# Front of a diffusion backbone step: one 512-wide context norm, two gated-unit weight loads behind x block 2, layer-1 modulation from half step 30

## The diff under test

Jobs 4 and 5 of the front (context blocks 2048 and 2304) become one job of 512 columns with one load, one set of squares, sums and roots; its modulated result is written in two parts, since the halves belong to two tiles of `HB`. Job 5 stays as a number without load or work, so all later jobs keep their buffers. Of the four gated-unit weight blocks, the last two are issued once job 1's x block has arrived. The loads of the conv3 weights change their order and what they wait for. The layer-1 modulation products, which ride on layer 0's feed-forward, start 30 half steps in instead of 12, one per 3 half steps instead of 4.

```diff
-    jobs = [(("in", b[0]), None, (0, 0), b) for b in CONV_BLOCKS]
+    jobs = [(("in", b[0]), None, (0, 0), b) for b in LAT_BLOCKS]
+    jobs.append((("in", 2048), None, (0, 0), (2048, 0, 1024, 512, 1)))
+    jobs.append((("in", 2304), None, None, CTX_BLOCKS[1]))
...
-    IN_GAPS = (10, 8, 8, 8, 4, 4)
-
-    n_in = len(CONV_BLOCKS)
+    IN_GAPS = (10, 8, 8, 8, 4)
+
+    n_in = 6
+    n_norms_in = 5
...
+    def parts_of(no):
+
+        _, sub_layer, _, (gt, grp, lt, n, v) = jobs[no]
+        if sub_layer is None and v:
+            return [(0, 1024, 0, 256), (1, 1024, 256, 256)]
+        return [(grp, lt, 0, n)]
...
     def h_key(l, s, gt):
 
+        if (l, s) == (0, 0):
+            return "in", min(gt, 2048)
...
 # ffn(l), on TensorE and on VectorE
                 if l == 0 and gi == 0:
-                    adas.push(idle(1), 12)
+                    adas.push(idle(1), 30)
                     for ng in range(24):
-                        adas.push(ada(1, ng), 4)
+                        adas.push(ada(1, ng), 3)
...
 # TensorE, ScalarE and VectorE
-        for no in range(n_in):
+        for no in range(n_norms_in):
             side.push(norm_in(no), IN_GAPS[no])
...
         for k in range(CONV_STEPS):
-            side.drain(6 if k == 4 else k + 1)
+            side.drain(k + 1)
...
 # modulate, ScalarE (VectorE's tensor_scalar for odd c is cut in the same way)
-            act.activation(HB[grp][:, c, lt:lt + n], ntmp[c % 4][:, :n], AF.Identity, bias=B_(l, s, c, v), scale=1.0
-                           ).then_inc(*nh.inc((key, c)))
+            for g, l0, c0, m in parts_of(no):
+                act.activation(HB[g][:, c, l0:l0 + m], ntmp[c % 4][:, c0:c0 + m], AF.Identity, bias=B_(l, s, c, v), scale=1.0
+                               ).then_inc(*nh.inc((key, c)))
...
 # GpSimd
         for ci in range(4):
+            if ci == 2:
+                pool.wait_ge(*x_ld[1].at(jobs[1][0]))
             pool.dma_start(out=cw1[ci][:], in_=cw1_d[ci]).then_inc(*cw1_ld[ci].inc(0, 16))
...
+        pool.wait_ge(*nt.at((("in", 1536), 7)))
+        for ci in (2, 3):
+            pool.dma_start(out=cw2[ci][:], in_=cw2_d[ci]).then_inc(*cw2_ld[ci].inc(0, 16))
         pool.wait_ge(*nt.at((("in", 2048), 7)))
         for ci in range(2):
             pool.dma_start(out=cw2[ci][:], in_=cw2_d[ci]).then_inc(*cw2_ld[ci].inc(0, 16))
-        pool.wait_ge(*nt.at((("in", 2304), 7)))
-        for ci in range(2, 4):
-            pool.dma_start(out=cw2[ci][:], in_=cw2_d[ci]).then_inc(*cw2_ld[ci].inc(0, 16))
...
-                        while ada1[0] < 24 and hc >= (4 * (ada1[0] - 4) + 14) // 5 + 3:
+                        while ada1[0] < 24 and hc >= (3 * (ada1[0] - 4) + 32) // 5 + 3:
...
 # SyncE
         load(1)
-        for no in range(2, n_in):
-            load(no)
-            by_phase(no - 2)
+        load(2)
+        by_phase(0)
+        load(3)
+        by_phase(1)
+        load(4)
+        by_phase(2)
+        by_phase(3)
         by_phase(4)
```

More of the change, by code:

```diff
@@ L1296, in act_prog @@
         y_hist = []
-        act.wait_ge(*nhd.at((("in", 2304), 7)))
+        act.wait_ge(*nhd.at((("in", 2048), 7)))
         for n_ in range(21):
@@ L1508, in pre @@
                 dve.wait_ge(*nt.at((key, c)))
-                dve.tensor_scalar(HB[grp][:, c, lt:lt + n], ntmp[c % 4][:, :n], B_(l, s, c, v), None, ALU.add
-                                  ).then_inc(*nhd.inc((key, c)))
+                for g, l0, c0, m in parts_of(no):
+                    dve.tensor_scalar(HB[g][:, c, l0:l0 + m], ntmp[c % 4][:, c0:c0 + m], B_(l, s, c, v), None, ALU.add
+                                      ).then_inc(*nhd.inc((key, c)))
         def norm_in(no):
@@ L1668, in dve_prog @@
         dve.wait_ge(*pad0.at("p"))
-        dve.wait_ge(*nsq[1].at((("in", 2304), 6)))
+        dve.wait_ge(*nsq[1].at((("in", 2048), 6)))
         def conv3_taps(ci):
```

## What the kernel has to compute

```python
def _adaln(cvec, w, b):                      # ada_w[l]: 1024 x 6144
    return (jax.nn.silu(cvec) @ w + b).reshape(cvec.shape[0], N_MOD, D_MODEL)

for l in range(2):
    mp, ms = _adaln(c_ctx[None], ada_w[l], ada_b[l]), _adaln(c, ada_w[l], ada_b[l])
    hp = _modulate(_rmsnorm(xp, norm_pre[l, 0]), mp[:, 0], mp[:, 1])
    hs = _modulate(_rmsnorm(xs, norm_pre[l, 0]), ms[:, 0], ms[:, 1])
    # l == 0, for both streams:
    u = h @ w_in                             # 1024 -> 2560: gate_b, gate_c, xa, and the gated unit (a, s)
    z = ub[..., :512] * sigmoid(ub[..., 512:])          # gated unit, then a 31-tap convolution
    ya = gate_b * depthwise3(gate_c * xa)
    out = concat([ya, silu(layernorm(depthwise31(z)))]) @ w_out
    x = x + gate * _rmsnorm(out, norm_post[l, 0])
    # then the SwiGLU feed-forward (hidden 2816) with its own norms and modulation
```

## Baseline

| | before |
|---|---|
| time, median of 3 | 2573.45 us (2571.75 to 2883.8) |
| profiled execution, its own time | 2578.38 us |
| its span, slowest of 8 cores (core 7) | 2576.8 us (cores 2555.3 to 2576.8) |
| TensorE busy | 2365.2 us, 92% |
| ScalarE, VectorE busy | 1331.4 us (52%), 1141.0 us (44%) |
| DMA, whole span | 222.78 MB, mean 86 GB/s |
| DMA, 26 to 62 us | 7.81 MB, mean 217 GB/s |
| idle of TensorE before the layer feed-forward products (L728) | 0.0 us |
| longest TensorE waits from 400 to 1000 us | 7.2 us, one for a norm's reciprocal root; 4.5 us, three for squares |
| x load of the front, 2048 KB each (L2133) | 13.1 us median from issue to landing |
| gated-unit weight loads, 512 KB each, issued 24.6 to 26.2 us | 28.5 us to landing, the two still in flight after 26 us |

### Its profile

The page is one execution under the profiler, slowest core; times in us unless marked ns, Lnnn a source line. Parts: engine busy times, 40 slices in busy tenths (PEclk is TensorE's granted clock), DMA queues, the critical chain, the costliest instruction groups (busy, mean ns, idle before and its releaser), DMA issues.

```text
span 2576.8 us, 39108 instructions; the slowest of 8 cores (2555.3 to 2576.8 us)
## 1 busy us (share of the span) xinstructions
PE 2365.2 (92%) x13152; PEld 1182.5 (46%) x13152; DVE 1141.0 (44%) x1692; ACT 1331.4 (52%) x1836; POOL 176.0 (7%) x254
## 2 busy tenths in 40 slices
PE   1879999899999999886799999999999899999997
PEld 0345545455554554543333333333345455555544
DVE  4422537632005421556655566777557621034204
ACT  2533448441125412554689999999967611132122
POOL 1000000111000000323300000000000000000000
PEclk9889999999999999988899999999999999999999
DMA  9652443999335842541100000000145643447512
GB/s 200 131 99 41 99 91 122 199 174 171 63 62 131 160 82 58 131 113 50 37 6 1 1 1 1 1 1 1 33 123 153 171 100 57 74 98 173 116 34 98
DMA packets 106414, 222.78 MB, mean 86 GB/s; under 512 B 15856, under 2 KB 40912, under 8 KB 105840
## 3 DMA queue, kind: packets, MB, share of 16 engines
q0 software_dynamic: 28640, 109.70, 25.7%
q1 hardware_dynamic: 77584, 110.58, 13.8%
HBM read 277.94 MB, written 43.06 MB: 125 GB/s over the span
## 4 chain that ended last, share of the span: by engine, by line
PE 79%; DVE 6%; DMA 5%; ACT 4%; issue 4%; POOL 1%; SPq 1%; DVEq 0%; ACTq 0%; POOLq 0%
PE psum L728 26%; PE psum L1067 10%; PE psum L1085 9%; PE psum L746 7%; PE psum L765 7%; PE psum L703 5%; PE psum L651 2%; DMA xblk<-x 2%; PE psum L815 2%; PE psum L800 2%; PE psum L1002 1%; PE psum L826 1%; PE psum L857 1%; DMA awb<-ada_w 1%; DVE ntmp L1890 1%
## 5 line engine op out<-in xcount | busy, mean ns | idle before, releaser
L728 PE MATMUL psum<-HB,wgu 128*128 128x512 bf16 (+1 forms) x4224 | 784.3, 347 | 0.0
L1462 ACT ACTIVATE pT<-psum 128x1024 bf16<-128x1024 f32 (+1 forms) x608 | 560.5, 999 | 34.4 <-PE psum L1067 26.4
L728 PEld LDWEIGHTS psum<-HB,wgu 128*128 128x128 bf16 x4224 | 414.3, 99 | 351.7 <-issue 13.6
L1584 DVE TENSOR_TENSOR actb<-psum,tmpf 128x512 bf16<-128x512 f32 (+1 forms) x264 | 158.7, 602 | 685.4 <-PE psum L728 608.7
L1218 ACT ACTIVATE tmpf<-psum 128x512 f32<-128x512 f32 (+1 forms) x264 | 137.5, 522 | 431.3 <-PE psum L728 430.8
L1890 DVE RECIPROCAL ntmp<-psum 64x512 f32<-64x512 f32 x80 | 268.4, 3355 | 155.9 <-PE psum L1085 155.1
L746 PE MATMUL psum<-actb,wdb 128*128 128x512 bf16 (+1 forms) x1056 | 190.7, 344 | 0.7 <-DVE actb L1584 0.7
L1067 PE MATMUL psum<-QG,KG 128*128 128x512 bf16 (+1 forms) x608 | 179.4, 376 | 8.8 <-ACT pT L1462 4.9
L1085 PE MATMUL psum<-pT,VG 128*128 128x512 bf16 (+1 forms) x608 | 178.7, 376 | 4.4 <-DVE QG L1901 4.4
L1085 PE MATMUL psum<-pT,VM 128*128 128x512 bf16 (+1 forms) x608 | 177.5, 373 | 4.3 <-DVE HB L1901 4.0
L1067 PE MATMUL psum<-HB,KM 96*128 96x512 bf16 (+1 forms) x608 | 176.9, 371 | 3.5 <-issue 1.7
(11 more groups left out here) (250 smaller groups left out, 2372.7 us busy)
## 6 DMA issues: line engine op xcount, KB each, us to landing
wgu<-wgu POOLq DMA_DIRECT2D x88, 512.0 KB, 7.7
x_scr<-xblk SPq DMA_DIRECT2D x12, 2048.0 KB, 8.1
xblk<-x_scr SPq DMA_DIRECT2D x12, 2048.0 KB, 21.2
xblk<-x SPq DMA_DIRECT2D x8, 2048.0 KB, 13.1
wdb<-wdn POOLq DMA_DIRECT2D x20, 704.0 KB, 7.6
awbx<-ada_w POOLq DMA_DIRECT2D x24, 512.0 KB, 13.6
wdl<-wdn POOLq DMA_DIRECT2D x12, 704.0 KB, 12.2
awb<-ada_w POOLq DMA_DIRECT2D x16, 512.0 KB, 14.0
```

The lines of the kernel that those rows point to most:

```text
L728: i = pe.matmul(ps[b][:, :n], wgu[s][:, kc, half * 128:(half + 1) * 128], HB[gi][:, kc, lt:lt + n], start=(kc == 0), stop=(kc == 7))
L1462: act.activation(pT[u % 4][:, :, :n], psum[:, b:b + 2, :n], AF.Exp, scale=0.125 if HEADS[j][0] == "g" else 96.0 ** -0.5).then_inc(*pe_x.in ...
L1584: dve.tensor_tensor(actb[:, hc, lt:lt + n], ps[ffn_bank(l, gi).of[("u", l, hc, gt)]][:, :n], tmpf[t_i % 4][:, :n], ALU.mult).then_inc(*hid ...
```

## On the chip

The edit hardly moved the run time (+0.29%).

The changed kernel took 2583.02 us, the kernel before on the same chip 2574.68 us (medians of 13 runs each). The ratio is 1.0029, with a 95% interval of 1.0018 to 1.0039, so the change made the kernel about 7.5 us slower. The ratios here leave out runs in which the cores of a die were slowed, the medians do not. The profiled execution has a span of 2579.6 us on its slowest core, core 5.

What follows compares the result with a forecast made beforehand. TensorE should bound from 60 us, but the front waits on x blocks and norms. Merge 15 us, held-back weights 3 us, modulation 0 us sum to 18 us; allowing for later waits, 2573.5 - 17 = 2556.5 us, range 2547 to 2568 us.

Steps and rivals of the forecast that it cites:

- The merged context norm: Front, 120 to 180 us: one norm removes the last x load and TensorE's idle time behind it, net 15 us.
- the 4 us taken off: Front: TensorE waits for the remaining x load, 2 MB where 1 MB took 9.23 us; 4 us against the gain.
- The two gated-unit weight loads held back: Front: 1 MB less beside x block 2's load shortens TensorE's 18.86 us wait; up to 5 us, 3 us counted.
- The sum of the front: Front: 15 us from the merged norm and 3 us from the held-back weights, 18 us in all.
- The layer-1 modulation at 0 us: Layer 0's feed-forward: modulation moves within it, products keep their number and show no idle time; 0 us.
- The strongest rival: Held-back weights late for step 0, modulation loads delaying feed-forward weights, eating the 18 us: 2576 us; no separate chance given.

Runs made afterwards that it cites:

- the front alone: The changed kernel with the layer-1 modulation and its loads put back to half step 12 and 4-step gaps: 2560.16 us against 2576.2, ratio 0.993.

## Review

### Why the prediction was wrong

The main cause of the measured outcome is the later and denser layer-1 modulation: its weight loads slow the x load of a context block that the first feed-forward waits for. Put back alone, it turns 2583.02 us into 2560.16 us; made alone on the kernel before, it costs 0.72% (0.46 to 0.98%), about 18.5 us. The prediction had counted it as 0 us.

- **The merged context norm: the mechanism was right, the size too high.** The prediction took 15 us for it: 18 us of idle time removed, less 2 us that may be left, plus 3 us because fewer products run at the low clock, less 4 us for the larger load. Alone it starts the products of the 3-tap convolution (conv3) 11.7 us earlier (180.8 to 169.1 us, medians of the cores) and is some 10 us faster by its ratio, 0.996 (0.9937 to 0.9983). The two long waits, 9.90 and 8.18 us, are gone, as said. The remaining 2 MB load takes 13.54 us there, where 1 MB had taken 9.23 us, close to the 4 us taken off. TensorE's wait for it grows from 4.0 to 8.45 us, and the eight products behind the wait take 3.62 us, at a granted clock of 0.50 (1.2 GHz), where eight take 1.89 us a little later; that was so behind the 4.0 us wait before, too.
- **The two gated-unit weight loads held back: right mechanism, undersized.** The prediction counted 3 us. With the merge alone the x block 2 took 25.96 us to land and conv3 started at 169.1 us; with the two loads held back too it took 17.69 us and conv3 started at 162.6 us, 6.5 us earlier. The held loads did not delay the first projection steps: no core of the changed kernel shows a wait for them.
- **The sum of the front came out, in part by luck.** 18 us were counted for the two, 18.2 us are seen at the start of conv3 with the front alone, and the ratio of that kernel, 0.993, is 18 us of 2576. But it is the sum of a term some 3 to 5 us too high and one some 4 us too low. With the front alone the prediction's range would have held.
- **The layer-1 modulation at 0 us: this step failed.** It looked at the products, which keep their number, and at the feed-forward's weights, whose products had no idle time and have none after. It didn't look at the x load that falls into the same stretch. In the kernel before, TensorE already waited 7.2 us there, and the load behind that wait took 13.1 us. Four modulation loads, sent in two pairs at 476.3 and 485.7 us, stretch the load that is issued at 476.59 us to 28.1 us, and the wait grows to 21.6 us. With those four loads sent early, and nothing else changed, the load took 10.1 us, the wait 3.6 us, and the kernel 2567.63 us. So the burst costs 15 to 18 us. All seven traces agree: with two modulation loads in flight beside it the x load takes 11.8 to 13.4 us in the mean of the cores, with four or five 20.0 to 23.8 us, with none 8.9 us.
- **The rest of the loss, some 7 us, comes with the later and denser products.** The kernel with those four loads sent early is that much slower than the one with the front alone. Its trace shows 8.1 us of idle time before modulation products as a mean of the cores, for their weights and for the PSUM bank that VectorE has still to read, where one product per 4 half steps shows none. TensorE is busy with the gate and up products for 203.6 us instead of 198.2 us (mean of the six cores whose records are complete): from 540 to 580 us its granted clock is 0.91 to 0.96 over the eight cores, and 1.00 on all of them with the front alone. Against these 13.5 us stand 7.1 us less idle time before norm sums, which leaves 6.4 us. The rate alone was also tried at the old start: with one product per 3 half steps from half step 12, and the first four loads early as before, the kernel took 1.0024 (0.9981 to 1.0067) of the time before, where one per 4 took 0.993 (0.9908 to 0.9953). There four later modulation loads met the x load, which took 24.3 us, so this prices the rate with its own collision. How the 7 us divide between start and rate stays open.
- **The strongest rival that the prediction named** had the held-back weights arrive too late and the denser modulation loads delay weights of the feed-forward, for 2576 us. It was nearer in kind than the forecast. The loads did collide, but with the x load, while TensorE never waited for the feed-forward's gate and up weights.

The Trainium skill, page "DMA: Bandwidth & Descriptors", section "Issuing engines are not separate DMA queues", says that transfers issued by different engines run on the same 16 DMA engines and interleave. The trace agrees: while the x load of SyncE's queue was in flight, GpSimd's queue took 70.5% of the 16 engines' time and SyncE's 21.3%; with the four loads moved away it was 27.1% and 52.1%. SyncE's queue also carried a 2 MB store in both.

### What to carry to other kernels

When work that rides on a stage is moved, move its loads with it in thought: list every transfer in flight at the new time, and above all the ones of another queue that an engine already waits for. A ring of buffers that was filled one load at a time, here beside a store, becomes a burst when its start condition is shifted, and the burst can fall on a load that is waited for; keep the early fill when only the products are to move. And where a change has several parts, price each by itself, for a part that is counted as nothing can take back all that the others gain, as here: 18 us gained by the front, some 18 to 25 us lost by the modulation.

### What the runs showed of the hardware that was not expected

The stretching of the x load is uneven between cores that run the same program. With the modulation alone moved, the 1 MB load took 27.3 to 28.3 us on cores 0, 2, 4 and 6 and 13.6 to 14.6 us on cores 1, 3, 5 and 7; before, it took 9.2 to 13.8 us on all eight. In the changed kernel cores 0, 2, 4, 5 and 7 took 24.7 to 28.8 us, and the others 14.4 to 19.3 us. With the modulation alone moved, the slow core of each pair (0 and 1, 2 and 3, 4 and 5, 6 and 7) was the one that issued the load later in its own time (493.9 to 496.4 us against 487.5 to 493.3 us). Why a core falls on one side was not tried. A second point: the releaser that the profile names for one and the same late load changed with the order of work, from ScalarE's reciprocal root to VectorE's modulation sums, so a wait is only understood once it is followed to a transfer.
